# Output projection begun inside the last head of the recurrence

### What is the reference?

```python
def c_layer(x, s0, w_in, norm_g, w_out, lb):
    q, f, i, g = split(x @ w_in, 4)                 # 16 heads x 128 each
    ...
    o, s_new = gla_chunked(q, k, v, logf, s0)       # per head
    o = o * lax.rsqrt(jnp.mean(jnp.square(o), axis=-1, keepdims=True) + RMS_EPS)
    o = o.reshape(B, T, D_MIX) * norm_g * jax.nn.silu(g)
    return o @ w_out, s_new                         # w_out: 2048 x 1024
# then x = layer_norm(ALPHA * x + mixer(x)); 512 prompt tokens and 64 sample tokens
```

### What does the change do?

The bank triple `bR` of the recurrence is now allocated outside it and handed on, so that `project_out` goes on accumulating in it. The last pass of the recurrence multiplies heads 0 to 7 into these three banks (tile 0 both halves, tile 1 left half), one head at a time between its phases, and heads 4 to 7 after the last phase. Four more blocks of `w_out` are loaded into the odd heads' buffer once head 15 is projected. `project_out` then does what is left of heads 0 to 7 (tile 1 right half, the sample tokens) first, and has 8 blocks to load in place of 12.

```diff
@@ recurrence
-        bR = [s.bank(f"bR{i}") for i in range(3)]
...
                     if h + 2 == HC:
                         sp.wait_ge(product_done, PRODUCTS * (h + 1))
-                        next_weights(sp)
+                        next_weights[0](sp)
                     for dst, src in (moves[h % 2], moves[2 + h % 2]):
                         sp.dma_start(dst[h // 2:h // 2 + 1], src[h // 2:h // 2 + 1]).then_inc(moved, 16)
+                sp.wait_ge(product_done, PRODUCTS * HC)
+                next_weights[1](sp)
                 store(HC - 1)
...
+                def project_ahead(k):
+                    if k % 4 == 0:
+                        pe.wait_ge(next_in[k // 4], 64)
+                    for n, (m, half) in enumerate(OUT_AHEAD):
+                        nc.tensor.matmul(bR[n][:, :], oT[:, k, m * P:(m + 1) * P], next_rows[k][:, 512 * half:512 * half + 512],
+                                         start=(k == 0), stop=False, skip_group_check=True)
+
                 for h in range(HC + 1):
...
                     if before:
                         project_rows(h)
+                    else:
+                        pe.wait_ge(added, ADDS * HC)
+                        pe.wait_ge(out_ready, len(next_rows))
+                        project_ahead(0)
                     if behind:
                         turn_values(h - 1)
...
                     else:
-                        for phase in (pairs, updates, outputs, own_outputs):
-                            phase(h - 1)
+                        pairs(h - 1)
+                        project_ahead(1)
+                        updates(h - 1)
+                        project_ahead(2)
+                        outputs(h - 1)
+                        own_outputs(h - 1)
+                        project_ahead(3)
                     if behind:
                         squares(h - 1)
+                for k in range(4, len(next_rows)):
+                    project_ahead(k)
...
+OUT_AHEAD = ((0, 0), (0, 1), (1, 0))
...
@@ project_out
-    AHEAD = 4
+    AHEAD = len(ahead)
...
-        acc = [[s.bank(f"acc{u}{b}") for b in range(2)] for u in range(2)]
+        acc = [begun[0:2], [begun[2], s.bank("acc11")]]
...
-                pe.wait_ge(ahead_in, 16 * AHEAD)
-                for k in range(16):
-                    if k >= AHEAD:
-                        pe.wait_ge(w_in[k], 16)
+                for k in range(AHEAD):
+                    project(1, k, (1,))
+                for k in range(AHEAD):
+                    project_sample(k)
+                for k in range(AHEAD, 16):
+                    pe.wait_ge(w_in[k], 16)
                     for m in range(2):
                         project(m, k)
-                for k in range(16):
-                    for half in range(2):
-                        last = nc.tensor.matmul(acc_s[n * half:n * half + n, :], ...
+                for k in range(AHEAD, 16):
+                    last = project_sample(k)
                 last.then_inc(ys_done, 1)
...
@@ build
+        out_rows = [a[:, k * D_MODEL:(k + 1) * D_MODEL] for a in arena[0:2] for k in range(4)]
+
+        def load_out(sp, first, arrived):
+            for k in range(first, first + 4):
+                sp.dma_start(out_rows[k], d["w_out_c"].rearrange("e r c -> (e r) c")[k * P:(k + 1) * P, :]).then_inc(arrived, 16)
```

More of the change, by code:

```diff
@@ L2002, in first_head, with recurrence @@
     return [(to[:, at], wv[:, :, c, 0:P]) for c, at in enumerate((1, 2, 0, 3))]
-def recurrence(nc, xT, w_in, consts, const_ready, state0, state_p, state_s, oT, ident, moves, arena, ahead_in, next_weights, spare, spare_free):
+def recurrence(nc, xT, w_in, consts, const_ready, state0, state_p, state_s, oT, ident, moves, arena, ahead_in, next_weights, next_rows, next_in, bR, spare, spare_free):
     wv = w_in.rearrange("e (k p) (s c) -> p (e k) s c", p=P, s=4)
@@ L2619, in recurrence, with project_out @@
     return all_stored
-def project_out(nc, oT, w_out, x1, kept_rows, ln_g, ln_b, y_rows, ahead, ahead_in, all_stored):
-    AHEAD = 4
+OUT_AHEAD = ((0, 0), (0, 1), (1, 0))
+def project_out(nc, oT, w_out, x1, kept_rows, ln_g, ln_b, y_rows, ahead, begun, all_stored):
+    AHEAD = len(ahead)
     n = TS
@@ L2628, in project_out @@
         w_rest, y2 = s.sb("w", [P, 16 - AHEAD, D_MODEL]), s.sb("y2", [n, 512])
-        w = [ahead[:, k * D_MODEL:(k + 1) * D_MODEL] if k < AHEAD else w_rest[:, k - AHEAD, :] for k in range(16)]
+        w = ahead + [w_rest[:, k, :] for k in range(16 - AHEAD)]
         norm = Norm(nc, s, ln_g, ln_b, 1)
-        acc = [[s.bank(f"acc{u}{b}") for b in range(2)] for u in range(2)]
+        acc = [begun[0:2], [begun[2], s.bank("acc11")]]
         acc_s = s.bank("acc_s")
@@ L2653, in _, with project, project_sample @@
             def _(pe):
-                def project(m, k):
-                    for half in range(2):
-                        last = nc.tensor.matmul(acc[m % 2][half][:, :], oT[:, k, m * P:(m + 1) * P],
-                                                w[k][:, 512 * half:512 * half + 512], start=(k == 0), stop=(k == 15))
+                def project(m, k, halves=(0, 1)):
+                    for half in halves:
+                        last = nc.tensor.matmul(acc[m % 2][half][:, :], oT[:, k, m * P:(m + 1) * P], w[k][:, 512 * half:512 * half + 512],
+                                                start=(k == 0), stop=(k == 15), skip_group_check=True)
                     if k == 15:
                         last.then_inc(y_done, 1)
-                pe.wait_ge(ahead_in, 16 * AHEAD)
-                for k in range(16):
-                    if k >= AHEAD:
-                        pe.wait_ge(w_in[k], 16)
+                def project_sample(k):
+                    for half in range(2):
+                        last = nc.tensor.matmul(acc_s[n * half:n * half + n, :], oT[:, k, SEQ:TOK], w[k][:, 512 * half:512 * half + 512],
+                                                start=(k == 0), stop=(k == 15), skip_group_check=True)
+                    return last
+                for k in range(AHEAD):
[4 more added lines that the diff above has]
+                    pe.wait_ge(w_in[k], 16)
                     for m in range(2):
                         project(m, k)
-                for k in range(16):
-                    for half in range(2):
-                        last = nc.tensor.matmul(acc_s[n * half:n * half + n, :], oT[:, k, SEQ:TOK], w[k][:, 512 * half:512 * half + 512],
-                                                start=(k == 0), stop=(k == 15))
+                for k in range(AHEAD, 16):
+                    last = project_sample(k)
                 last.then_inc(ys_done, 1)
@@ L2778, in build @@
         w_out_ab = d["w_out_ab"].rearrange("e r c -> (e r) c")
-        merge_in, rec_in, out_in, rec_const_ready = (sem(n) for n in ("merge_ahead_in", "rec_w0_in", "out_ahead_in", "rec_const_ready"))
+        merge_in, rec_in, rec_const_ready = (sem(n) for n in ("merge_ahead_in", "rec_w0_in", "rec_const_ready"))
+        out_in = [sem(f"out_ahead_in{i}") for i in range(2)]
         with ExitStack() as s:
@@ L2820, in load_head @@
                 sp.dma_start(to, what).then_inc(rec_in, 16)
-        def load_out(sp):
-            for k in range(4):
-                sp.dma_start(ahead[:, k * D_MODEL:(k + 1) * D_MODEL], d["w_out_c"].rearrange("e r c -> (e r) c")[k * P:(k + 1) * P, :]).then_inc(out_in, 16)
+        out_rows = [a[:, k * D_MODEL:(k + 1) * D_MODEL] for a in arena[0:2] for k in range(4)]
+        def load_out(sp, first, arrived):
+            for k in range(first, first + 4):
+                sp.dma_start(out_rows[k], d["w_out_c"].rearrange("e r c -> (e r) c")[k * P:(k + 1) * P, :]).then_inc(arrived, 16)
         merge(nc, d["h"], d["z"], d["oA"], d["ocmp"], d["oslc"], d["owin"], xp2, xs2, d["w_out_ab"], d["ln_g"], d["ln_b"], x1, x1T, ident,
@@ L2828, in build @@
         oT = keep(top, "oT", [P, HC, TOK])
+        three = [top.enter_context(nc.psum_tensor(f"three{i}", [P, 512], F32)) for i in range(3)]
         rec_stored = recurrence(nc, x1T, d["w_in_c"], [to for to, what in rec_consts] + [lbp, gain], rec_const_ready,
@@ L2831, in build @@
                                 d["out18"].rearrange("e b h k v -> (e b h) k v"), d["out19"].rearrange("e b h k v -> (e b) h k v"),
-                                oT, ident, old_rows(d), arena, rec_in, load_out, [x1[:, m, :] for m in range(TILES)], x1_kept)
+                                oT, ident, old_rows(d), arena, rec_in,
+                                [lambda sp: load_out(sp, 0, out_in[0]), lambda sp: load_out(sp, 4, out_in[1])], out_rows, out_in, three, [x1[:, m, :] for m in range(TILES)], x1_kept)
         yp = d["out0"].rearrange("b (m p) c -> (b m) p c", p=P)
         project_out(nc, oT, d["w_out_c"], x1, d["x1"], d["ln_g"], d["ln_b"],
-                    [yp[m] for m in range(TILES)] + [d["out1"].rearrange("b t c -> (b t) c")], ahead, out_in, rec_stored)
```

(1 more changed line is left out.)

### Where does the old version spend its time?

How to read it: one execution, slowest core, us unless ns; L and a number is a source line. 1 busy time by engine, 2 the same in 40 slices (tenths; PEclk the granted TensorE clock), 3 DMA queues, 4 the chain that set the end, 5 groups by cost and what they waited for, 6 DMA issues and landing times. The chain is left out here.

```text
span 2291.7 us, 36982 instructions
## 1 busy us (share of the span) xinstructions
PE 2113.2 (92%) x14522; PEld 1551.7 (68%) x14522; DVE 1095.0 (48%) x2549; ACT 733.5 (32%) x1517; POOL 440.5 (19%) x454
## 2 busy tenths in 40 slices
PE   8999999888989586999888999789999999999898
PEld 7888888644457354888555644468888878888543
DVE  3111211356655234333666523367778677777332
ACT  0000011466654122121344420035445454454300
POOL 5422333234440001442333310000000000000000
PEclk9999999999999798999999999899999999999799
DMA  6333223121159997553344473348999979899900
GB/s 163 125 99 94 64 77 79 54 76 41 42 200 417 408 388 276 224 196 147 134 165 170 170 197 107 98 158 269 302 301 299 315 248 314 282 299 313 320 36 23
DMA packets 214572, 440.67 MB, mean 192 GB/s; under 512 B 60640, under 2 KB 173809, under 8 KB 197761
## 3 DMA queue, kind: packets, MB, share of 16 engines
q1 hardware_dynamic: 206944, 362.46, 47.9%
q0 software_dynamic: 7456, 75.86, 9.1%
HBM read 411.58 MB, written 165.23 MB: 252 GB/s over the span
## 5 line engine op out<-in xcount | busy, mean ns | idle before, releaser
L2139 PE MATMUL rec_bR<-x1T,arena 128*128 128x256 f32 x768 | 179.1, 379 | 0.9 <-DVE rec_qq L2493 0.9
L2139 PEld LDWEIGHTS rec_bR<-x1T,arena 128*128 128x128 f32 x768 | 144.6, 190 | 20.6 <-DVE rec_qq L2493 1.3
L2401 POOL TENSOR_TENSOR rec_v_own<-rec_rows,row_own 64x512 f32<-64x512 f32 x16 | 16.6, 1038 | 737.8 <-PE rec_bX L2247 599.1
L580 POOL TENSOR_TENSOR pab_w<-pab_w 128x512 f32<-128x512 f32 (+2 forms) x76 | 112.1, 1475 | 221.2 <-PE pab_bZ L368 130.9
L817 ACT ACTIVATE ap_sc<-ap_sc,ap_nmax 128x128 f32<-128x128 f32 (+1 forms) x192 | 106.2, 554 | 82.5 <-DVE ap_nmax L847 81.3
L1479 PE MATMUL cmp_bH<-cmp_xT,cmp_w 128*128 128x256 f32 x512 | 132.1, 383 | 0.5 <-DVE qd L1553 0.5
L847 DVE CUSTOM_DVE_ANT_0 ap_sc<-ap_bS,ap_bias 128x128 f32<-128x128 f32 (+1 forms) x192 | 86.5, 488 | 68.0 <-PE ap_bS L762 32.6
L1520 DVE COPY cmp_xT<-cmp_bT 128x512 f32<-128x512 f32 x80 | 55.3, 692 | 109.6 <-PE cmp_bT L1468 109.5
L785 PEld LDWEIGHTS ap_bT<-ident,ap_sc 128*128 128x128 f32 x480 | 52.5, 142 | 76.1 <-POOL ap_sc L881 68.2
L785 PE MATMUL ap_bT<-ident,ap_sc 128*128 128x128 f32 x480 | 73.6, 285 | 30.6 <-ACT ap_pT L832 19.1
L1479 PEld LDWEIGHTS cmp_bH<-cmp_xT,cmp_w 128*128 128x128 f32 x512 | 88.9, 193 | 8.1 <-issue 0.9
(11 more groups left out here) (479 smaller groups left out, 4628.6 us busy)
## 6 DMA issues: line engine op xcount, KB each, us to landing
out<-in_cache_a_k SPq DMA_DIRECT2D x8, 8160.0 KB, 29.2
out<-in_cache_a_v SPq DMA_DIRECT2D x8, 8160.0 KB, 28.8
arena<-in_w_in_c SPq DMA_DIRECT2D x64, 512.0 KB, 6.8
sa_ring<-in_cache_a_v SPq DMA_DIRECT2D x25, 1024.0 KB, 11.6
arena<-in_cache_a_k SPq DMA_DIRECT2D x23, 1024.0 KB, 14.1
sa_ring<-in_cache_a_k SPq DMA_DIRECT2D x17, 1024.0 KB, 24.0
arena<-in_cache_a_v SPq DMA_DIRECT2D x15, 1024.0 KB, 25.3
pab_w<-in_w_in_ab SPq DMA_DIRECT2D x128, 64.0 KB, 2.3
```

The lines of the kernel that those rows point to most:

```text
L580: nc.gpsimd.tensor_tensor(to, a, b, op).then_inc(sums, 1)
L2139: last = nc.tensor.matmul(bank[:, 0:SEQ // 2], left[:, k, :], right[:, k, :], start=(first and k == 0), stop=(k == 3), skip_group_check=True)
```

### How fast was the old version?

| | us |
|---|---|
| median of 3 executions (2296.37 to 2299.73) | 2297.32 |
| the profiled execution | 2293.52 |
| its span in the trace | 2291.7 |
| TensorE busy | 2113.2 |
| VectorE busy | 1095.0 |
| ScalarE busy | 733.5 |
| mean granted clock of TensorE, share of full | 0.958 |

### Did it help?

The kernel needs nearly the same time, 0.29% less.

The changed kernel took 2289.87 us (median of 19 executions, 2284.97 to 2296.34), the kernel before 2297.69 us (median of 19, 2293.0 to 2302.48). The medians are 7.82 us apart, which is 0.34%. The comparison on record puts the ratio at 0.9971, with a 95% interval of 0.9962 to 0.9979: 0.29% faster, or 4.8 to 8.7 us. The profiled execution of the changed kernel took 2284.97 us, its span is 2283.2 us, and it is the fastest of the 19; the granted clock over the whole is 0.962.

A forecast was written before the change was run, and what follows sets the result against it. TensorE was taken to set the end, nearly all output projection. Idle time 7.8 us plus clock 4 less 1 for late weights made about 11 at most, taken as 10: 2287 us, between 2281 and 2293.

The forecast's parts named there:

- the idle time won: Last head and before the projection: TensorE's idle times filled by moved matmuls, 7.8 us saved after 0.5 for block change.
- the gain by the clock: Wait before the projection, once filled, no longer lowers the clock: 3 us there and about 1 us in the squares.
- the phases' three idle times: Between the last head's phases: TensorE's idle times of 1.22, 0.76 and 1.01 us can be won.
- the wait for the norm of head 15: Ahead of the projection: TensorE's 5.31 us wait is covered by heads 4 to 7, 10.3 us, which outlast the norm.
- going over from the recurrence's instructions to the projection's: Between recurrence and projection: the change of block still leaves about 0.5 us of idle time.
- the wait for the second four blocks of `w_out`: Before head 4: weights queued behind an 8 MB copy arrive at about 2156 us, costing 0 to 2 us of waiting.
- The 8 blocks that the projection loads later: In the projection: the later load of eight blocks has 10 us of other matmuls to hide behind.
- the low stretch in 2135 to 2140 us: Last head: first dip to clock 0.50 lies ahead of most of the change and costs what it costs now.
- the later dip, at the wait for the norm: Before the projection: second clock dip to 0.50 vanishes once the wait is filled, 3 us and about 1 in the squares.
- The strongest case against the change: Last head: low clock stays, 20.7 us of moved matmuls take nearly twice as long, about 2304 us; slower given 0.06.

### Why was the prediction right in its range and wrong in two of its steps?

The prediction was 2287 us, 10 us of gain, in 2281 to 2293; 2289.87 us were measured. The direction and the range held. Two terms of the sum did not: the idle time won was 5 us smaller than forecast, the gain by the clock nearly 3 us larger. That the errors partly cancelled was not foreseen, and the range held in part by that.

**Main cause of the measured outcome.** The changed kernel is faster because TensorE runs the last head's phases without their idle times (3.0 us less) and at full clock (4.4 us less in the phases, 1.2 us in the squares). It is no faster than 7 to 8 us because it then waits 6.4 us for four blocks of `w_out` that are queued behind an 8 MB copy. With the matmuls put between the phases alone, and nothing behind them, the kernel took 2288.4 us beside 2289.81 us for the whole change: with that queue order, the first half alone reaches as much as the whole. With the copy issued behind the weights and nothing else altered it took 2280.18 us: the order holds back another 8 us by the traces of this stage, 9.6 us by the medians.

**Idle time: 7.8 us expected, less 0 to 2 us for late weights; 1.6 us measured.** I had forecast that the phases' three idle times and the wait for the norm of head 15 would vanish. That was right; all four did, and going over from the recurrence's instructions to the projection's cost 0.30 us where 0.5 was allowed. The step that failed is the wait for the second four blocks of `w_out`, which TensorE needs for heads 4 to 7. Their arrival was placed well, at about 2156 us; TensorE's records resume at 2156.74. What was placed badly is when TensorE asks for them. I had it reach head 4 at about 2156 us too, since I let the phases run as slowly as before; it finished the last squares at 2150.36 us and stood for 6.38 us. The 8 blocks that the projection loads later were forecast to hide behind other matmuls, and they did: no wait for them is in the records.

The Trainium skill, in "DMA: Bandwidth & Descriptors", section "Queues, rings and completion order", says that each DMA engine takes the descriptors of a ring in order. The traces agree: with the copy 6.2 us ahead of them the weights landed after 26.7 us, ahead of the copy after 5.3 us.

**Clock: 4 us expected, 6.7 us measured.** I said that the low stretch in 2135 to 2140 us lies ahead of most of the change and would cost what it costs now. That step was wrong. In the kernel before, the clock fell at about 2133 us, after TensorE had waited 1.22 us ahead of the transposes and 0.76 us ahead of the pairs, and it stayed at 0.50 for 10 us in which the records call TensorE busy for 9.86 us. With three wide matmuls ahead of the transposes and three behind the pairs it never fell there, and the phases' own matmuls took 5.96 us in place of 10.37. With all eight heads' matmuls behind the phases it fell again, and that kernel took 2289.86 us. So what I took for a fixed cost of that place depends on the matmuls put around it. I expected the later dip, at the wait for the norm, to vanish; its cost fell from 2.8 us in the projection's first matmuls to 1.7 us in heads 4 to 7, because an idle time of 6.38 us had taken the place of one of 5.31. With the copy behind the weights it did vanish.

The Trainium skill, in "TensorE: Matmul & The Clock Gate", section "What's actually happening", has the clock's level set by how busy TensorE has been recently. The long idle times here agree with it: in the two traces of the changed kernel and in the one with matmuls between the phases only, the clock was at 1.00 when the gap of 6.38, 6.16 or 5.31 us began and at 0.50 when it ended. But the clock was also low where no such gap stood: the stretch of 2133 to 2143 us shows that a high busy share in the records does not tell on which level the clock is.

The two misses are one. The phases became 4.4 us shorter than I had them, and that went into the wait, as the weights' arrival did not move. A sum of separate terms has no place for that: a gain ahead of a wait whose end is fixed elsewhere is worth nothing until the wait is moved.

**The other side.** The strongest case against the change was that the low clock would stay through the longer last head and nearly double the time of the 20.7 us of moved matmuls. In none of the five traces with the change or a part of it did it stay that long. With matmuls between the phases, the clock fell behind head 15's products only where TensorE had stood idle; with all of them behind the phases, it was low in the phases and in the first 4 us of the moved matmuls, which cost 2.2 us. The 2304 us given for this case do not come out of its own terms: 20.7 us more and 7.8 us less than 2297.3 would be about 2310 us.

**What stays open.** The matmuls between the phases both fill the idle times there and add wide work. Which of the two keeps the clock up was not tried apart. The first low stretch, 3 to 4 us at the end of head 15's products, is in all six traces and is not explained. Stretches like it, with TensorE busy throughout, are in earlier passes of the recurrence too: in the first trace of the changed kernel the clock was 0.50 from 1641 to 1644 us.

### What carries over to other kernels?

Work moved into a stage of small, dependent matmuls may pay through the clock as well as through the gaps, so compare the granted clock of the stage before and after, and price moved work at the clock that it brings. When you shorten what stands ahead of a load, look again at when that load lands: it may become the wait. A small load that is needed soon belongs ahead of a large copy that nobody waits for; here the order of two issues was worth about as much as the change itself, 8 us by the traces of this stage.

### What did the runs show of the hardware that was not expected?

- TensorE fully occupied by its records (9.86 of 10.00 us) at a clock of 0.50, with the granted clock at 1.00 in the same phases once twelve 128x512 matmuls are put ahead of and between them, three at a time. This was so in four traces of four.
- Executions of one kernel spread over some 9 to 11 us, and the two traces of the changed kernel show a difference of that size that does not come from this stage. They are 8.7 us apart in span and differ by 0.3 us from head 15's last product to the end. The 9.0 us between their starts arise earlier: 5.2 us ahead of the recurrence (its first row projection starts at 1479.3 us in one and 1484.5 in the other) and 3.7 us in its heads, where TensorE's first row projection to its last took 612.0 us in one and 615.7 us in the other. In stretches of 30 us of the recurrence, 8 in one and 10 in the other show a clock below 1.00.
